# Weighing the second norm's shift on VectorE among the keys, and moving units in the weight stream

### Which function is being tuned?

```python
mod = silu(cond) @ w_mod + b_mod                   # (1024,) @ (1024, 6144), for c_ctx and for c
sh1, sc1, g1, sh2, sc2, g2 = split(mod, 6)
h = rmsnorm(x, norm1_g) * (1 + sc1) + sh1
u, q, k, v, rg, bg = split(h @ w_in)               # w_in (1024, 10240)
a = silu(rmsnorm(dwconv31(u1 * sigmoid(u2)))) @ w_conv_out
y, state = retention, both directions, 4 heads     # scores q k, decay masks, values; new state of the context
x = x + g1 * ((sigmoid(ga) * a + sigmoid(gb) * (silu(rg) * headnorm(y)) @ w_ret_out) @ w_out)
h2 = rmsnorm(x, norm2_g) * (1 + sc2) + sh2
x = x + g2 * (relu(h2 @ w_mlp1) ** 2 @ w_mlp2)
return rmsnorm(x, final_norm_g)
```

### What was edited?

The blocks MB(1, k) are weighed on VectorE too, among the keys, into the part of `p32` that heads 2 and 3 fill later, in eight places (WEIGHED); TensorE sums the two accumulators once after the keys of head 3 (item WS), and turns the sum into columns after the last key product (WC), so `mod_sums` of f = 1 and `mod_columns(1)` leave the z stage. In the weight stream the eight units move from the z stage to the keys, the key unit (1, 1) moves ahead of the f = 0 blocks that stood before it, and two of the four state units are loaded and multiplied after the sixth z product instead of after the eighth. After the seventh z eviction no taps are done: they follow the last eviction.

```diff
--- before.py
+++ after.py
@@ -77,9 +77,9 @@
     m = lambda n: [("MB", 0, k) for _, k in zip(range(n), mb)]
     items = [("K01", 0)] + m(2) + [("K", 1, 0), ("Q", 0)] + m(1) + [("Q", 1), ("SC", 0)] + m(3) + [("K", 1, 1)]
     for h in range(2, H):
-        items += m(1) + [("K", h, 0), ("SC", h - 1), ("Q", h), ("K", h, 1)]
-
-    items += [("RG", 0), ("RG", 1), ("MS",)] + [("RG", i) for i in range(2, NBANK)] + [("SC", H - 1), ("MC",), ("SK",)]
+        items += m(1) + [("K", h, 0)] + ([("WS",)] if h == H - 1 else []) + [("SC", h - 1), ("Q", h), ("K", h, 1)]
+
+    items += [("WC",), ("RG", 0), ("RG", 1), ("MS",)] + [("RG", i) for i in range(2, NBANK)] + [("SC", H - 1), ("MC",), ("SK",)]
     assert next(mb, None) is None
     return items
 
@@ -90,32 +90,40 @@
 GAP_SUMS = [("MB", MF - 1, k) for k in range(KB // 2, KB)]
 
 
-WEIGHED_AT = {("MB", 2, k): k for k in range(KB)}
-LATE_SUMS = {1: [("MB", 1, k) for k in range(4)], 3: [("MB", 1, k) for k in range(4, KB)],
-             6: [("MB", MF - 1, k) for k in range(KB // 2)]}
+MOD_SEQ = {1: 0, 0: 1, 2: 2, 3: 3}
+WEIGHED_AT = {("MB", f, k): KB * x + k for x, f in enumerate((1, 2)) for k in range(KB)}
+
+WEIGHED = {("Q", 0): [0], ("SC", 0): [1], ("K", 1, 1): [2], ("K", 2, 0): [3, 4, 5], ("SC", 1): [6], ("K", 2, 1): [7]}
+LATE_SUMS = {4: [("MB", MF - 1, k) for k in range(KB // 2)]}
+
+
+STATE_VALUES = {5: [0, 1], KB - 1: [2, 3]}
 
 
 def stream_units():
 
     units = []
     for it in EARLY:
+        units += [("MB", 1, k) for k in WEIGHED.get(it, ()) if it[0] != "K"]
         if it[0] == "K01":
             units += [("K", 0, 0)] + PAIRS[0] + [("K", 0, 1)] + [u for pair in PAIRS[1:] for u in pair] + [("K", 1, 0)]
         elif it[0] == "Q":
             units += [("Q", it[1], 0), ("Q", it[1], 1)]
+            if it[1] == 1:
+                units.append(("K", 1, 1))
         elif it[0] == "SK":
             units += [("SK", 0), ("SK", 1)]
         elif it[0] == "RG":
             units += [("RG", 2 * it[1]), ("RG", 2 * it[1] + 1)]
         elif it[0] in ("K", "MB") and it not in units:
             units.append(it)
+        units += [("MB", 1, k) for k in WEIGHED.get(it, ()) if it[0] == "K"]
     units += [("RG", n) for n in range(2 * NBANK, 16)]
     for j in range(KB):
         units += [("U", j), ("U", j + KB)]
-    late = [u for k in sorted(LATE_SUMS) for u in LATE_SUMS[k]]
     for k in range(KB):
-        units += [("MB", 2, k)] + late[2 * k:2 * k + 2]
-    units += [("SV", e) for e in range(4)]
+        units += [("MB", 2, k)] + LATE_SUMS.get(k, [])
+        units += [("SV", e) for e in STATE_VALUES.get(k, ())]
     for h in range(H):
         for x in (0, 1):
             units += [("S0", h, x), ("V", h, 2 * x), ("V", h, 2 * x + 1)]
@@ -396,7 +404,9 @@
         LAST = DONE["K", H - 1, 1]
         V_DONE = USED["V", H - 1, 3]
 
-        mod_bank = lambda f: 5 if f == 2 else 6
+        mod_bank = lambda f: {1: 7, 2: 5}.get(f, 6)
+        turned_at = lambda f: ps[:, mod_bank(f) if f else 7, 16 * (f == 1):16 * (f == 1) + 16]
+        weighed_into = lambda f, w: p32[:, :, H - 2 + w, :] if f == 1 else macc[:, w, :, :]
 
         def summed(f):
 
@@ -730,24 +740,25 @@
                     hi, lo = parts(u)
                     dve.tensor_tensor(lo[:, :, :], slot(u)[:, :, :], hi[:, :, :].bitcast(F32), ALU.subtract).then_inc(w_lo, 1)
 
-                def weigh(k):
-
-                    u = ("MB", 2, k)
+                def weigh(f, k):
+
+                    u = ("MB", f, k)
                     loaded(dve, u)
+                    if (f, k) == (1, 0):
+                        dve.wait_ge(pe_split, DONE["K", 0, 1])
                     for w in (0, 1):
-                        c = cond[:, w, k:k + 1]
+                        c, into = cond[:, w, k:k + 1], weighed_into(f, w)
                         if k == 0:
-                            mm = dve.tensor_scalar(macc[:, w, :, :], slot(u)[:, :, :], c, None, ALU.mult)
+                            mm = dve.tensor_scalar(into, slot(u)[:, :, :], c, None, ALU.mult)
                         else:
-                            dve.wait_ge(macc_ok, 2 * k - 1 + w)
-                            mm = dve.scalar_tensor_tensor(macc[:, w, :, :], slot(u)[:, :, :], c, macc[:, w, :, :],
-                                                          ALU.mult, ALU.add)
+                            dve.wait_ge(macc_ok, 2 * WEIGHED_AT[u] - 1 + w)
+                            mm = dve.scalar_tensor_tensor(into, slot(u)[:, :, :], c, into, ALU.mult, ALU.add)
                         mm.then_inc(macc_ok, 1)
 
                 def mod_rows(f):
 
-                    if f == 2:
-                        dve.wait_ge(macc_sums, 1)
+                    if f in (1, 2):
+                        dve.wait_ge(macc_sums, f)
                     else:
                         dve.wait_ge(pe_sums, summed(f))
                     dve.tensor_copy(flat(rows[:, :, :]), ps[:, mod_bank(f), 0:2 * P]).then_inc(mrow_ok, 1)
@@ -756,13 +767,13 @@
 
                     b = MG + KB * f
                     by_half = lambda t_: t_.rearrange("p (j x) -> p x j", x=2)
-                    turned = ps[:, mod_bank(f) if f else 7, 0:16].rearrange("p (x j w) -> p x j w", x=2, w=2)
-                    dve.wait_ge(mc_full, f + 1)
+                    turned = turned_at(f).rearrange("p (x j w) -> p x j w", x=2, w=2)
+                    dve.wait_ge(mc_full, MOD_SEQ[f] + 1)
                     for w in (0, 1):
                         mo = dve.tensor_tensor(by_half(mod[:, b:b + KB, w]), turned[:, :, :, w], by_half(v(V_BM + b, KB)), ALU.add)
                     mo.then_inc(mod_ok, 1)
                     if b == M_SC2:
-                        dve.wait_ge(mod_ok, f + 1)
+                        dve.wait_ge(mod_ok, MOD_SEQ[f] + 1)
                         for w in (0, 1):
                             mo = dve.scalar_tensor_tensor(scale2[:, :, w], mod[:, b:b + KB, w], 1.0, v(V_N2), ALU.add, ALU.mult)
                         mo.then_inc(mod_ok, 1)
@@ -934,6 +945,9 @@
                 for it in EARLY:
                     for u in AHEAD.get(it, ()):
                         low(SPLIT_AT[u])
+                    if it[0] != "SC":
+                        for k in WEIGHED.get(it, ()):
+                            weigh(1, k)
                     if it[0] == "K01":
                         dve.wait_ge(rrow_ok, G3)
                         norm_k(0, 0)
@@ -956,11 +970,17 @@
                         weigh_scores(it[1])
                         if it[1] + 1 < H:
                             norm_k(it[1] + 1, 0)
+                            for k in WEIGHED.get(it, ()):
+                                weigh(1, k)
                             decay_mask(it[1] + 1)
                             rotate_k0(it[1] + 1)
                     elif it[0] == "K" and it[2] == 1:
                         norm_k(it[1], 1)
                         rotate_k1(it[1])
+                    elif it[0] == "WS":
+                        mod_rows(1)
+                    elif it[0] == "WC":
+                        mod_part(1)
                     elif it[0] == "MS":
                         mod_rows(0)
                 mod_part(0)
@@ -1031,6 +1051,7 @@
                 def context_z():
 
                     dve.wait_ge(zc_full, 1)
+                    dve.wait_ge(z_ok, KB - 1)
                     for k in range(KB):
                         part = slice(k * H * OC, (k + 1) * H * OC)
                         dve.tensor_scalar(zt[:, part], flat(rsumc[:, :, :]), mod[:, M_SH1 + k, 0:1], None,
@@ -1053,20 +1074,16 @@
                                              scale1[:, k, 1:2], zt[:, :].rearrange("p (h n) -> p h n", h=H),
                                              ALU.mult, ALU.add).then_inc(z_ok, 1)
                     if k < KB - 1:
-                        weigh(k)
-                        conv_taps(7)
-                    if k == 4:
-                        mod_rows(1)
-                    if k == 5:
-                        mod_part(1)
+                        weigh(2, k)
+                        conv_taps(7 if k < KB - 2 else 0)
 
                 for d in (0, 1):
                     for h in range(H):
                         dve.wait_ge(eq_ok, H * d + h + 1)
                         dve.tensor_tensor(qs[:, d, 2 * h:2 * h + 2, :], q[:, 2 * h:2 * h + 2, OC:], each(eq[:, d, h, :], 2),
                                           ALU.mult).then_inc(qs_ok, 1)
-                weigh(KB - 1)
-                conv_taps(63)
+                weigh(2, KB - 1)
+                conv_taps(70)
                 mod_rows(2)
 
                 def center_y(h):
@@ -1126,7 +1143,7 @@
                     return last
 
                 dve.wait_ge(ld_xo, 16)
-                dve.wait_ge(mod_ok, 1)
+                dve.wait_ge(mod_ok, 2)
                 for i in range(4):
                     dve.wait_ge(pe_units, full("WO", i))
                     for x in (0, 1):
@@ -1221,21 +1238,30 @@
                     loaded(pe, u)
```

(55 more changed lines are left out.)

### Where does the old version spend its time?

The page is one execution under the profiler, slowest core; times in us unless marked ns, Lnnn a source line. Parts: engine busy times, 40 slices in busy tenths (PEclk is TensorE's granted clock), DMA queues, the critical chain, the costliest instruction groups (busy, mean ns, idle before and its releaser), DMA issues.

```text
span 599.9 us, 10340 instructions; the slowest of 8 cores (595.0 to 599.9 us)
## 1 busy us (share of the span) xinstructions
PE 576.4 (96%) x4338; PEld 547.9 (91%) x4338; DVE 361.3 (60%) x744; ACT 165.2 (28%) x268; POOL 64.2 (11%) x45
## 2 busy tenths in 40 slices
PE   4799999999999999999999999999999999999996
PEld 3577999999999999977798899999999999999996
DVE  4576887557365959987999589600114312276774
ACT  4565513131203430000020123810001111165651
POOL 0000221212104600000001416100000000000000
PEclk8799999999999999999999999999999999999999
DMA  8999945132149998837469969988888988889831
GB/s 249 317 324 337 319 149 195 71 107 70 42 132 283 292 338 291 233 110 227 126 211 271 313 225 312 294 268 269 269 274 252 310 259 270 271 275 328 299 128 39
DMA packets 37918, 140.20 MB, mean 234 GB/s; under 512 B 4208, under 2 KB 4336, under 8 KB 37616
## 3 DMA queue, kind: packets, MB, share of 16 engines
q1 hardware_dynamic: 37872, 139.54, 72.6%
HBM read 138.41 MB, written 1.11 MB: 233 GB/s over the span
## 4 chain that ended last, share of the span: by engine, by line
PE 92%; DMA 4%; DVE 2%; issue 1%; SPq 0%; ACT 0%; DVEq 0%
PE ps L1310 44%; PE ps L1302 13%; PE ps L1554 8%; PE ps L1427 7%; DMA ring<-w_shared 4%; PE ps L1269 3%; PE ps L1556 3%; PE ps L1391 2%; PE ps L1351 2%; PE ps L1466 2%; PE ps L1228 2%; PE ps L1207 1%; PE ps L1284 1%; PE ps L1215 1%; DVE macc L743 0%
## 5 line engine op out<-in xcount | busy, mean ns | idle before, releaser
L1310 PE MATMUL ps<-hown,ring 128*128 128x144 f32 (+1 forms) x896 | 118.1, 293 | 0.0
L1310 PEld LDWEIGHTS ps<-hown,ring 128*128 128x128 f32 x896 | 116.8, 190 | 0.4 <-ACT q L598 0.4
L1005 DVE SCALAR_TENSOR_TENSOR conv<-glu,vec,conv 128x192 f32<-128x192 f32 x240 | 81.6, 415 | 0.0
L1310 PEld LDWEIGHTS ps<-h,ring 128*128 128x128 f32 x512 | 63.0, 190 | 0.7 <-issue 0.5
L1310 PE MATMUL ps<-h,ring 128*128 128x144 f32 x512 | 63.4, 286 | 0.0
L1554 PE MATMUL ps<-hidp,m2hi 128*128 128x288 f32 x256 | 62.8, 339 | 0.0
L1556 PE MATMUL ps<-hidp,m2lo 128*128 128x144 f32 x248 | 57.0, 230 | 0.0
L1554 PEld LDWEIGHTS ps<-hidp,m2hi 128*128 128x128 f32 x256 | 47.7, 189 | 0.0
L731 DVE TENSOR_TENSOR m2lo<-ring,m2hi 128x1024 fp32r<-128x1024 f32 x32 | 38.1, 1222 | 15.7 <-ACT m2hi L533 15.7
L1556 PEld LDWEIGHTS ps<-hidp,m2lo 128*128 128x128 f32 x248 | 47.4, 191 | 0.0
L1310 PE MATMUL ps<-z,ring 128*128 128x144 f32 x256 | 34.2, 287 | 2.9 <-DMA ring<-w_shared 2.9
(11 more groups left out here) (222 smaller groups left out, 904.1 us busy)
## 6 DMA issues: line engine op xcount, KB each, us to landing
ring<-w_shared SPq DMA_DIRECT2D x232, 512.0 KB, 5.8
xT<-x_t SPq DMA_DIRECT2D x8, 576.0 KB, 17.4
xraw<-x_rows SPq DMA_DIRECT2D x8, 512.0 KB, 9.6
ring<-w_mine SPq DMA_DIRECT2D x6, 512.0 KB, 5.5
dist<-dist_t SPq DMA_DIRECT2D x1, 2080.0 KB, 24.1
rope<-rope_t SPq DMA_DIRECT2D x1, 1024.0 KB, 18.5
xo<-x_own SPq DMA_DIRECT2D x1, 576.0 KB, 8.5
y_t<-outb SPq DMA_DIRECT2D x2, 288.0 KB, 2.2
```

The costliest lines, as they stand in the source:

```text
L1005: dve.scalar_tensor_tensor(grid(conv[:, k, :]), src, w, grid(conv[:, k, :]), ALU.mult, ALU.add).then_inc(cv, 1)
L1310: mm = pe.matmul(out, slot(u)[:, k, :], rhs(k), start=(first and k == 0), stop=(last and k == KB - 1))
```

### How long did it take before?

| | before |
|---|---|
| time, median of 3 (lowest to highest) | 602.87 us (601.74 to 679.54) |
| profiled execution: time / span of its slowest core | 602.07 / 599.9 us |
| spans of the 8 cores in it | 595.0 to 599.9 us |
| TensorE matmul busy | 576.4 us, 96% |
| VectorE busy | 361.3 us, 60% |
| ScalarE / GpSimd busy | 165.2 / 64.2 us |
| DMA moved | 140.20 MB, 234 GB/s mean |

### Faster or slower?

The kernel needs nearly the same time, 0.26% less.

| | before | after |
|---|---|---|
| time, median of 12 runs each | 602.4 us | 600.48 us |
| ratio after / before, 95% interval | | 0.9974 (0.9961 to 0.9986) |
| the same change on a second chip | 600.73 us | 600.51 us, 0.9982 (0.9964 to 1.0) |
| profiled execution: time / span of its slowest core | 602.07 / 599.9 us (core 7) | 598.19 / 596.4 us (core 1) |
| VectorE busy | 361.3 us | 380.2 us |

The change gains 0.26%, some 1.6 us of 602.4 us, where 3.7 us had been forecast. Runs in which a die ran at a lower clock throughout are left out of every ratio; two of the experiments kept only one run by that and have no interval, and their rows are read on cores of full clock.

A forecast was written before the change was run, and what follows sets the result against it. TensorE was taken to bound the kernel wherever the change acts. Terms: -2.7 (work leaving TensorE) + 0.3 (weighings among the keys) - 1.3 (values) = -3.7 us, from 602.87 to about 599.2 us, range 596.0 to 602.6.

The forecast's parts named there:

- What left TensorE: Z stage: two batches of sums, 3.72 us together, leave TensorE; one sum of 1.00 us replaces them; net 2.7 us less.
- VectorE pays among the keys: Keys: eight weighings, 19.8 us on VectorE, fall into idle stretches; one overruns by 0.5 us; at most 0.3 us counted.
- The strongest way to the other side: Keys: VectorE falls behind, products wait some 2 us at each of four heads, values wait as before; about 608 us.
- The values get 1.3 us shorter: Values: of 2.9 us waiting for weights, 1.3 us credited as saved, because TensorE also arrives 3.6 us sooner.
- the argument on weights: Values: earlier last z eviction and two more value units in place cut the 2.9 us weight waits; 1.3 us credited.
- The eviction about 1 us sooner: End of z: without the taps ahead, VectorE's last eviction comes about 1 us sooner, freeing the slot holding value transfers.

### Why was the prediction wrong?

**The outcome.** The forecast was 3.7 us faster, 599.2 us; measured were 0.26% or about 1.6 us (600.48 against 602.4 us), and 0.18% on a second chip. The main cause: the change made TensorE reach the mean of the first head's values before GpSimd had folded them (the fold is GpSimd's addition of the two halves of the head's output y). GpSimd's fold takes 0.79 us when VectorE is silent, but 13.98 us beside VectorE's run of convolution taps, and TensorE stood 1.7 to 2.9 us, on every core; its clock was then halved for some 3 us on five of eight. Moving nine taps from that run into an idle stretch of VectorE, and nothing else, removed both, and the kernel took 0.9923 of the time before instead of 0.9982: 3.5 us.

**What left TensorE (forecast -2.7 us): right in kind, and too small.** The forecast took away two batches of sums, 1.86 us each, and put one sum of 1.00 us in their place. In the traces the keys grew by 1.63 us (the sum 1.00, the turning into columns 0.34, the rest 0.3), and z with the state's values shrank by 4.96 us: 3.72 us of sums, some 0.6 us of columns, and another 0.6 us of short waits around them. Net -3.3 us, against a forecast of -2.7 + 0.3 = -2.4 us. This error of 0.9 us in the kernel's favour hides part of the miss in the values.

**VectorE pays among the keys (forecast +0.3 us): right that it is nearly free.** The eight weighings fill its idle stretches (three of them 7.25 us of the 7.52 us), one makes the next norming about 1 us late, and TensorE waits for nothing in the keys. The key products keep their 12.7 to 13.0 us. The strongest way to the other side, VectorE falling behind and each head's products waiting some 2 us, did not come.

**The values get 1.3 us shorter: this step failed.** The forecast reasoned from the waits for weights alone, and let TensorE arrive 3.6 us sooner. The values became 1.30 us longer, 51.88 to 53.18 us from the first value product to the gates, and TensorE arrived 5.0 us sooner. The waits for weights did fall, from 2.9 to 0.7 us between the slowest cores. What was left out is who else must be ready by then. Between the second head's values and the third's, TensorE takes the mean of y, for which GpSimd must have folded y:

```profile
320.28 13.98 POOL L504 TENSOR_TENSOR ym<-y 128x288 f32<-128x288 f32 x1 [114.70 <-ACT y L650]
...
313.77 19.84 DVE L1025 SCALAR_TENSOR_TENSOR conv<-glu,vec,conv 128x192 f32<-128x192 f32 x60
333.52 0.85 DVE L1021 TENSOR_SCALAR conv<-glu,vec 128x192 f32<-128x192 f32 x2
...
335.10 0.51 PE L1494 MATMUL ps<-ym,ones_v 128*128 128x144 f32 x2 [2.04 <-POOL ym L513]
```

These are timelines of GpSimd, VectorE and TensorE in the changed kernel. The fold starts at 320.28 us inside the 60 taps, which end at 333.61 us, and ends at 334.26 us, 0.65 us after them: of the 0.79 us that it needs, it got almost nothing done before. The kernel before has the same situation, and there it was hidden:

```profile
327.02 6.62 POOL L494 TENSOR_TENSOR ym<-y 128x288 f32<-128x288 f32 x1 [121.37 <-ACT y L640]
...
313.16 19.83 DVE L1005 SCALAR_TENSOR_TENSOR conv<-glu,vec,conv 128x192 f32<-128x192 f32 x60
...
340.48 0.51 PE L1474 MATMUL ps<-ym,ones_v 128*128 128x144 f32 x2
```

Its fold ended at 333.64 us, the sum was ready 0.8 us later, and TensorE came for it only at 340.48 us. The change brought TensorE there 7.4 us sooner (333.06 us), while the taps ended 0.6 us later (333.61 instead of 332.99 us). So 6 us of slack turned into 2.04 us of waiting.

The fold, and not the weights, now sets the length of the stage. In the changed kernel it is 51.5 us on three cores and 53.1 to 53.2 us on the five whose clock was halved, whether a core waited 0 or 1.0 us for weights. In the kernel before it was 48.5 us on the three cores that waited for no weights, and 51.9 us on the slowest. With nine taps moved into VectorE's idle stretch it was 48.5 us on four cores and 50.9 us on the longest. So once the fold is out of the way, the argument on weights gives about 1.0 of its 1.3 us; that comes from one trace of each kernel.

**Why the taps did not end sooner as well.** TensorE does two state units, 3.57 us, between the sixth and seventh z products, and VectorE stood idle for 3.55 us until the seventh came. From there to the end of the run it works without a break. With all four state units behind the last product again, the seventh eviction needed no wait, no core waited for GpSimd, and the kernel took 0.9937 of the time before. With the units left in their new place and nine taps put into the idle stretch it took 0.9923. The move of the units therefore cost nothing beyond the hole that it opened for VectorE, and work put into the hole removed that cost; a gain of the move itself is not shown.

**The clock.** The chip made the wait dearer than it looks. Stretches of core 0 of the changed kernel (PE, PEld, DVE, ACT, POOL busy with counts, granted clock, DMA share, GB/s):

```profile
331.00:335.00 4.00, 1.19 (x18) 0.63 (x11) 3.56 (x11) 0.27 (x1) 3.50 (x2) 0.99 0.98 314
335.00:338.00 3.00, 3.00 (x15) 3.00 (x14) 2.74 (x5) 0.68 (x1) 2.40 (x4) 0.50 1.01 340
338.00:341.00 3.00, 3.00 (x26) 3.00 (x25) 3.00 (x10) 0.00 (x0) 0.17 (x1) 0.94 0.04 16
```

After 2.8 us without work TensorE runs at 0.50, the lower level of 1.2 GHz, and does 15 matmuls where the next 3 us see 26. Core 1, the slowest, waited 2.04 us, and its clock fell somewhat later:

```profile
335.10:336.60 1.50, 1.50 (x12) 1.50 (x13) 0.95 (x2) 0.16 (x1) 0.80 (x1) 0.97 0.81 240
336.60:339.60 3.00, 3.00 (x15) 3.00 (x15) 3.00 (x7) 0.53 (x1) 1.78 (x3) 0.50 0.97 347
339.60:342.60 3.00, 3.00 (x26) 3.00 (x26) 3.00 (x10) 0.00 (x0) 0.00 (x0) 0.95 0.12 45
```

On this core the value products behind the wait took 2.86 + 1.64 us instead of 1.96 + 0.89 us: 1.65 us on top of 2.04 us. Sum for that core: -2.2 (weights) + 2.0 (wait) + 1.65 (clock) = +1.45 us, close to the +1.30 us that the chains show.

**The eviction about 1 us sooner.** The last z eviction did come earlier (305.62 instead of 307.42 us), yet in both kernels TensorE was then still at the state's values. With the seven taps put back ahead of it, TensorE waited 0.5 us for it and 0.5 us for the scaled queries, and 0.6 us less for the fold (1.4 instead of 2.0 us on core 1). So that part of the change saves up to 1 us of waits, which the wait for the fold takes back; the one time of that kernel (597.66 us, beside 600.63 us for the kernel before) shows no cost of putting the taps back.

### What carries over to other kernels?

When the bounding engine arrives somewhere sooner, list everything that it needs there, not only the transfers: an operation of another engine that shows a long span in the trace (here a fold of 6.62 us whose twins took 0.80 us) is a sign that its end hangs on something else, and its slack has to be counted before anything is moved against it. Ask of work that is moved between two products which engine will idle there, and give that engine something from behind its next deadline. A pause to let the other engine through moves the clash to the next fold: it cost 0.4% here instead of saving.

### What did the runs show of the hardware?

- **A fold that GpSimd starts after a pause inside a run of VectorE's taps waits for the whole run.** It ended some 0.65 us after the last SCALAR_TENSOR_TENSOR in five kernels, whatever its start: spans of 6.62, 8.28, 10.92, 12.65 and 13.98 us for one operation that takes 0.79 us alone. It goes on beside TENSOR_SCALARs of one tile input (in the changed kernel two of them run from 333.52 us, and the fold ends at 334.26 us). The Trainium skill, SBUF — State Buffer, section "Who interferes with whom", says that a VectorE instruction with two SBUF inputs contends with a GpSimd instruction that reads SBUF. The same page of the Trainium skill, section "Summary: rules for kernel authors", says that the second to issue blocks until the first finishes. The trace agrees on who contends (taps read `glu` and `conv`, 13.98 against 0.79 us), but the wait was longer than one instruction: some forty taps of 0.33 us each went by.
- **A fold that has begun before the run is not held, nor is one right behind another GpSimd instruction.** In the kernel before, the second fold starts at 341.14 us, 0.56 us ahead of 30 taps, and takes 0.80 us. The fold of the squares starts at 342.58 us, inside these taps but only 0.07 us behind GpSimd's previous instruction, and takes 0.80 us too. Now the taps are held: the one beside it takes 0.95 us, where later ones show 0.40 us, and the 30 take 11.02 us. In the kernel in which VectorE paused for the first fold, the fold of the squares came 1.44 us after GpSimd's previous instruction, 0.89 us into the same 30 taps; it took 9.73 us and they took 9.97 us. Timelines of GpSimd and VectorE in the kernel before:

```profile
341.14 0.80 POOL L494 TENSOR_TENSOR ym<-y 128x288 f32<-128x288 f32 x1 [6.71 <-PE ps L1474]
...
342.58 0.80 POOL L494 TENSOR_TENSOR yv<-ysq 128x288 f32<-128x288 f32 x1
...
341.70 11.02 DVE L1005 SCALAR_TENSOR_TENSOR conv<-glu,vec,conv 128x192 f32<-128x192 f32 x30
...
342.65 0.95 DVE L1005 SCALAR_TENSOR_TENSOR conv<-glu,vec,conv 128x192 f32<-128x192 f32 x1
```

The last row is one of the 30 taps, shown alone.

- **One wait of TensorE of 1.9 to 2.9 us can halve its clock.** In the changed kernel the clock fell to 0.50 for some 3 us on five cores, within 0.3 us of the wait's end on two (waits of 2.8 and 2.9 us) and 1.3 to 1.4 us behind it on three (2.0, 2.4, 2.9 us). It stayed at 1.00 on three (1.7, 2.3, 2.5 us). In the same kernel on the second chip it fell behind waits of 1.9 to 2.9 us on five cores and stayed at 1.00 behind 1.5, 2.0 and 2.4 us. The length of the wait alone doesn't decide it. The two waits of 1.5 and 1.4 us for weights in the kernel before left it at 1.00.
